# Values of branches B and C in plain float32 column tiles, in place of three float32r products of two-part operands

**Trace summary.** The page is one execution under the profiler, slowest core; times in us unless marked ns, Lnnn a source line. Parts: engine busy times, 40 slices in busy tenths (PEclk is TensorE's granted clock), DMA queues, the critical chain, the costliest instruction groups (busy, mean ns, idle before and its releaser), DMA issues.

```text
span 1277.9 us, 17739 instructions
## 1 busy us (share of the span) xinstructions
PE 1269.3 (99%) x6827; PEld 1084.1 (85%) x6827; DVE 866.6 (68%) x1244; ACT 683.5 (53%) x936; POOL 40.7 (3%) x59
## 2 busy tenths in 40 slices
PE   9999999999999999999999999999999999999997
PEld 7888888888888888888888888888888888888886
DVE  6576667656888775566675666765578887655665
ACT  7454555445766455444554444554477653645444
POOL 0311100000000000000000000000000000000000
PEclk9999999999999999999999999999999999999999
DMA  8698855574645545555455555465556355455551
GB/s 282 224 289 252 252 201 194 198 230 149 214 122 188 185 165 197 192 180 186 175 187 197 197 192 181 156 222 187 184 184 218 124 179 184 181 197 197 197 187 44
DMA packets 59214, 245.08 MB, mean 192 GB/s; under 512 B 21344, under 2 KB 27616, under 8 KB 32408
## 3 DMA queue, kind: packets, MB, share of 16 engines
q1 hardware_dynamic: 58144, 242.54, 54.6%
q10 hardware_dynamic: 984, 1.80, 0.4%
q0 software_dynamic: 32, 0.02, 0.0%
HBM read 239.07 MB, written 5.27 MB: 191 GB/s over the span
## 4 chain that ended last, share of the span: by engine, by line
PE 97%; DMA 1%; POOL 1%; issue 0%; ACT 0%; DVE 0%; SPq 0%; POOLq 0%; DVEq 0%; ACTq 0%
PE bank L756 29%; PE bank L723 16%; PE bank L725 16%; PE bank L724 16%; PE bank L760 15%; PE bank L1066 2%; PE bank L814 1%; PE bank L821 1%; PE bank L1080 1%; DMA raw<-in_stream 1%; PE bank L986 0%; DMA gate<-in_lam 0%; POOL lam_exp L403 0%; POOL bias L424 0%; ACT whi L460 0%
## 5 line engine op out<-in xcount | busy, mean ns | idle before, releaser
L1181 DVE TENSOR_TENSOR wlo<-raw,whi 128x2048 fp32r<-128x2048 f32 x209 | 479.1, 2294 | 274.9 <-ACT whi L460 270.6
L460 ACT ACTIVATE whi<-raw 128x2048 fp32r<-128x2048 f32 x206 | 393.4, 1912 | 229.5 <-PE bank L760 139.9
L756 PE MATMUL bank<-xT,whi 128*128 128x512 f32 x1664 | 414.8, 391 | 0.0
L756 PEld LDWEIGHTS bank<-xT,whi 128*128 128x128 f32 x1664 | 301.8, 188 | 55.3 <-issue 0.5
L760 PEld LDWEIGHTS bank<-xT,wlo 128*128 128x128 f32 x1664 | 220.2, 190 | 12.8
L760 PE MATMUL bank<-xT,wlo 128*128 128x256 f32 x1664 | 224.1, 282 | 0.0
L723 PE MATMUL bank<-whi,xT 128*128 128x512 f32 x432 | 171.6, 397 | 0.0
L725 PE MATMUL bank<-whi,xT 128*128 128x512 f32 x432 | 168.5, 390 | 0.0
L724 PE MATMUL bank<-wlo,xT 128*128 128x512 f32 x432 | 168.4, 390 | 0.0
L723 PE MATMUL bank<-whi,hTh 128*128 128x512 f32 x320 | 124.8, 390 | 0.4 <-DVE hTl L1223 0.4
L724 PE MATMUL bank<-wlo,hTh 128*128 128x512 f32 x320 | 124.5, 389 | 0.0
(11 more groups left out here) (169 smaller groups left out, 1140.2 us busy)
## 6 DMA issues: line engine op xcount, KB each, us to landing
raw<-in_stream SPq DMA_DIRECT2D x209, 1024.0 KB, 4.8
bias<-t_rows SPq DMA_DIRECT2D x24, 256.0 KB, 6.5
bias<-in_rpb SPq DMA_DIRECT2D x16, 256.0 KB, 7.8
masked<-bias SPq DMA_DIRECT2D x8, 512.0 KB, 6.9
bias<-masked SPq DMA_DIRECT2D x8, 512.0 KB, 4.6
raw<-in_stream SPq DMA_DIRECT2D x10, 256.0 KB, 6.5
x<-in_x SPq DMA_DIRECT2D x4, 256.0 KB, 5.0
raw<-in_stream ACTq DMA_DIRECT2D x2, 256.0 KB, 4.0
```

Of the source, the lines that this page charges most:

```text
L460: act.activation(whi[:, s, :], raw[:, s, :], ACT.Copy).then_inc(hi_ready, 1)
L756: return pe.matmul(dst[blk][:, :], whi[:, s, w], xT[:, 4 * a + k, :, :].rearrange("p a s -> p (a s)"), start=start, stop=stop)
L1181: dve.tensor_tensor(wlo[:, s, :], raw[:, s, :], whi[:, s, :].bitcast(F32), ALU.subtract).then_inc(unit_split, 1)
```

**Starting point.**

| what | value |
|---|---|
| median of 3 runs | 1279.23 us (1278.7 to 1279.29) |
| span of the profiled execution | 1277.9 us |
| TensorE (PE) busy | 1269.3 us, 99%, 6827 matmul records |
| VectorE (DVE) busy | 866.6 us, 68% |
| ScalarE (ACT) busy | 683.5 us, 53% |
| DMA | 245.08 MB, mean 192 GB/s |
| granted TensorE clock | 0.9 or more of full speed in all 40 slices |

**Reference program.**

```python
for l in range(2):                                  # DEPTH
    x = x + 0.5 * swiglu(rmsnorm(x), w1, w3, w2)    # 1024 -> 2816 -> 1024
    p = rmsnorm(x) @ w_in                           # q, k, v of A, B, C and three gates
    o_c[h] = P_c[h] @ V_c[h]                        # 8 heads, (256 x 256) @ (256 x 64)
    o_b[h] = P_b[h] @ V_b[h]                        # 8 heads, (256 x 256) @ (256 x 64)
    o_a[h] = attn_a[h] @ V_a[h]                     # 4 heads, (256 x 256) @ (256 x 128)
    x = x + (sum_i sigmoid(g_i) * (o_i @ w_br_i)) @ w_o
    x = x + 0.5 * swiglu(rmsnorm(x), w1b, w3b, w2b)
```

**Patch.** For pairs 0 to 7 of each layer, `turn_probs` leaves its transposes in PSUM as before, and ScalarE copies them once to plain float32 (`pT`). VectorE's `values_to_lo`, ScalarE's copy of V to `vh`, and GpSimd's zeroing of the other head's columns are gone. Values are four plain float32 matmuls with 128x64 weights and 256 moving columns: head m = 0 writes result partitions 0 to 63, m = 1 writes 64 to 127, and the two alternate.

```diff
                             act.wait_ge(probs_turned, n_probs_turned(l, j - 1, m))
-                            act.activation(pTh[:, m, :, :] if j <= 8 else pTa[:, :, :], ...
+                            act.activation(pT[:, m, :, :] if j <= 8 else pTa[:, :, :], ...
-                    if 1 <= j <= 8:
-                        if j > 1:
-                            act.wait_ge(pv_done, l * 12 + j - 1)
-                        act.activation(map_columns(vh[:, :, :]), v_of_pair(j - 1), ACT.Copy).then_inc(v_hi, 1)
...
                 def turn_probs(s):
-                    if 1 <= s <= 8:
-                        pe.wait_ge(pT_split, l * 16 + 2 * s)
-                    elif s:
-                        pe.wait_ge(pT_hi, n_probs_turned(l, s - 1, 0))
+                    if s:
+                        pe.wait_ge(pT_copied, n_probs_turned(l, s - 1, 1 if s <= 8 else 0))
...
                 def values(s):
-                        pe.wait_ge(pT_split, l * 16 + 2 * s + 2)
-                        pe.wait_ge(v_split, l * 8 + s + 1)
+                        pe.wait_ge(pT_copied, n_probs_turned(l, s, 1))
...
-                        for m in range(2):
-                            for kb in range(TILES):
-                                w = slice(kb * P, (kb + 1) * P)
-                                last = three(o_turns(b, blk // 2)[:, blk % 2, :], vh[:, m, w], vl[:, m, w], pTh[:, m, kb, :],
-                                             pTl[:, m, kb, :], m == kb == 0, m == kb == 1)
+                        for kb in range(TILES):
+                            for m in range(2):
+                                d0 = blk * P + DH * m
+                                last = pe.matmul(o_turns(b, blk // 2)[DH * m:DH * m + DH, blk % 2, :], v[:, b, kb, d0:d0 + DH],
+                                                 pT[:, m, kb, :], start=kb == 0, stop=kb == 1)
...
-                def values_to_lo(s):
-                    for m in range(2):
-                        dve.wait_ge(pT_hi, n_probs_turned(l, s, m))
-                        dve.tensor_tensor(pTl[:, m, :, :], bank[4 + m][:, :].rearrange("p (a b) -> p a b", a=2),
-                                          pTh[:, m, :, :].bitcast(F32), ALU.subtract).then_inc(pT_split, 1)
-                    dve.wait_ge(v_hi, l * 8 + s + 1)
-                    dve.tensor_tensor(map_columns(vl[:, :, :]), v_of_pair(s), map_columns(vh[:, :, :].bitcast(F32)),
-                                      ALU.subtract).then_inc(v_split, 1)
...
-                    if 1 <= j <= 8:
-                        values_to_lo(j - 1)
```

More of the change, by code:

```diff
@@ L85 @@
 PER_SLOT = [sum(slot_of(u) == s for u in range(UNITS)) for s in range(SLOTS)]
-def map_columns(ap, other=False):
-    return bass.AP(ap.tensor, ap.offset + (DH if other else 0), [list(ap.ap[0]), [S - DH if other else S + DH, 2], [P, TILES], [1, DH]])
 def bcast(ap, n):
@@ L121, in build @@
         hTl = sb("hTl", [P, 2, S], F32R)
-        vh, vl = hTh, hTl
         hTh_last = sb("hTh_last", [P, 2, S], F32R)
@@ L132, in build @@
         probs = sb("probs", [P, 2, TILES, S])
-        pTh = sb("pTh", [P, 2, TILES, S], F32R)
-        pTl = sb("pTl", [P, 2, TILES, S], F32R)
+        pT = sb("pT", [P, 2, TILES, S])
         o = sb("o", [P, TILES, HEADS_W])
@@ L147, in build @@
         t5_lo = sb("t5_lo", [32, T5_HEADS], F32R)
-        onehot_hi = pTh[0:32, 0, :, :].rearrange("p a b -> p (a b)")
+        onehot_hi = oTh[0:32, 0:2, :].rearrange("p a b -> p (a b)")
         sumsq = sb("sumsq", [P, TILES])
@@ L188, in build @@
                   "pv_done", "o_turned", "t5_product", "y_done", "row_product"))
-        hi_ready, quarter_hi, squared, silu_done, h_hi, v_out, gate_ready, exp_done, pT_hi, v_hi, o_hi, pair_hi = map(
+        hi_ready, quarter_hi, squared, silu_done, h_hi, v_out, gate_ready, exp_done, pT_copied, o_hi, pair_hi = map(
             sem, ("hi_ready", "quarter_hi", "squared", "silu_done", "h_hi", "v_out", "gate_ready", "exp_done",
-                  "pT_hi", "v_hi", "o_hi", "pair_hi"))
+                  "pT_copied", "o_hi", "pair_hi"))
         (unit_split, quarter_ready, quarter_scaled, quarter_split, meansq_ready, pair_split, diag_ready, row_ready, gated, h_split, qk_ready, biased,
-         rden_ready, mixed, normed, pT_split, v_split, o_ready, a_squared, a_mean, a_normed, o_split, branch_read,
+         rden_ready, mixed, normed, o_ready, a_squared, a_mean, a_normed, o_split, branch_read,
          t5_biased, a_premix, branch_added) = map(
             sem, ("unit_split", "quarter_ready", "quarter_scaled", "quarter_split", "meansq_ready", "pair_split", "diag_ready", "row_ready", "gated",
-                  "h_split", "qk_ready", "biased", "rden_ready", "mixed", "normed", "pT_split", "v_split", "o_ready", "a_squared", "a_mean",
+                  "h_split", "qk_ready", "biased", "rden_ready", "mixed", "normed", "o_ready", "a_squared", "a_mean",
                   "a_normed", "o_split", "branch_read", "t5_biased", "a_premix", "branch_added"))
@@ L202, in build @@
             sem, ("ff_diag_ready", "ff_row_product", "ff_row_ready", "ff_ones_set", "half_copied", "summed", "a_scaled", "qk_half", "qk_summed"))
-        pool_pow, rstd_ready, a_rstd_ready, half_set, setup_done, lam_step, bias_masked, zeros_set, ones_set = map(
-            sem, ("pool_pow", "rstd_ready", "a_rstd_ready", "half_set", "setup_done", "lam_step", "bias_masked", "zeros_set", "ones_set"))
+        pool_pow, rstd_ready, a_rstd_ready, half_set, setup_done, lam_step, bias_masked, ones_set = map(
+            sem, ("pool_pow", "rstd_ready", "a_rstd_ready", "half_set", "setup_done", "lam_step", "bias_masked", "ones_set"))
         def n_unit(l, u, i=0):
@@ L266, in n_qk @@
             return l * 24 + b * 8 + c * 4 + blk + 1
-        def v_of_pair(s):
-            return v[:, s // 4, :, s % 4 * P:s % 4 * P + P].rearrange("p t (m d) -> p m t d", m=2)
         def product_banks(j):
@@ L426, in _ @@
                 pool.memset(ones, 1.0).then_inc(ones_set, 1)
-                for part in (vh, vl):
-                    pool.memset(map_columns(part[:, :, :].bitcast(F32), other=True), 0.0).then_inc(zeros_set, 1)
                 pool.wait_ge(a_mean, l + 1)
@@ L672, in _ @@
                             act.wait_ge(probs_turned, n_probs_turned(l, j - 1, m))
-                            act.activation(pTh[:, m, :, :] if j <= 8 else pTa[:, :, :], bank[4 + m][:, :].rearrange("p (a b) -> p a b", a=2),
-                                           ACT.Copy).then_inc(pT_hi, 1)
-                    if 1 <= j <= 8:
-                        if j > 1:
-                            act.wait_ge(pv_done, l * 12 + j - 1)
-                        act.activation(map_columns(vh[:, :, :]), v_of_pair(j - 1), ACT.Copy).then_inc(v_hi, 1)
+                            act.activation(pT[:, m, :, :] if j <= 8 else pTa[:, :, :], bank[4 + m][:, :].rearrange("p (a b) -> p a b", a=2),
+                                           ACT.Copy).then_inc(pT_copied, 1)
                     if j < PAIRS:
@@ L1072, in values @@
                     if b == BA:
-                        pe.wait_ge(pT_hi, n_probs_turned(l, s, 0))
+                        pe.wait_ge(pT_copied, n_probs_turned(l, s, 0))
                         if s == 4 * BA:
@@ L1082, in values @@
                     else:
-                        pe.wait_ge(pT_split, l * 16 + 2 * s + 2)
-                        pe.wait_ge(v_split, l * 8 + s + 1)
+                        pe.wait_ge(pT_copied, n_probs_turned(l, s, 1))
                         if b == BB and blk % 2 == 0:
                             pe.wait_ge(o_split, l * 6 + blk // 2 + 1)
-                        if s == 0:
-                            pe.wait_ge(zeros_set, l * 2 + 2)
-                        for m in range(2):
-                            for kb in range(TILES):
-                                w = slice(kb * P, (kb + 1) * P)
-                                last = three(o_turns(b, blk // 2)[:, blk % 2, :], vh[:, m, w], vl[:, m, w], pTh[:, m, kb, :],
-                                             pTl[:, m, kb, :], m == kb == 0, m == kb == 1)
+                        for kb in range(TILES):
[3 more added lines that the diff above has]
+                                                 pT[:, m, kb, :], start=kb == 0, stop=kb == 1)
                     last.then_inc(pv_done, 1)
```

**Outcome.** The edit saved 0.5% of the run time.

The kernel after takes 1273.03 us, the median of 5 runs (1272.29 to 1273.07), against 1279.15 us for the kernel before on the same chip (1278.7 to 1279.29). The ratio is 0.995, with a 95% interval of 0.9939 to 0.9961. So the change takes off 6.1 us, and the interval allows 5.0 to 7.8.

What follows compares the result with a forecast made beforehand. The prediction took TensorE's matmul stream to bound the kernel: a pair falls from 1.52 to about 1.10 us, a gain of 0.42 to 0.44, times 16 pairs 7 us, giving 1272.3 us in a range of 1268.5 to 1281.

Steps and rivals of the forecast that it cites:

- the length of its matmul stream: Whole kernel, mixing stage too: TensorE bounds it, the chain of waits being 97% PE; a pair goes from 1.52 to about 1.10 us.
- the work taken from VectorE, ScalarE and GpSimd: Work removed from the other engines: claimed to lie off the critical path and given no gain.
- one plain float32 matmul for two passes: Values of a pair: four plain matmuls are eight passes of 0.225 us each, 1.80 us one after the other.
- the column tiles run side by side: Values of a pair: the two heads' column tiles likely overlap, so eight passes take 0.90 us instead of 1.80.
- the alternation of the two heads: Order of a pair's value matmuls: claimed to favour running the column tiles side by side; no separate size given.
- two changes of tiling: Around a pair's values: whole array to column tiles, and the change to the scores' 64-row tiles, about 0.1 us each.
- 0.90 + 0.2: Values of a pair: 0.90 us of overlapped passes plus 0.2 us for changes of tiling, about 1.10 us.
- strongest rival: Values of a pair: column tiles do not overlap, 1.80 + 0.2 us, kernel 1287 us; chance of slower 0.18.

**Why the prediction was right.**

A pair here is two heads of width 64; there are 16 pairs in the two layers, and TensorE works off the values of each pair between the products of two weight units.

- The main cause, shown: the two heads of a pair run side by side in two column tiles of the array, and that more than makes up for plain float32 being the dearer form. With V padded with zeros to 128 columns, so that the same plain float32 products fill the whole array and can't overlap, the kernel took 1284.03 us; with column tiles it takes 1273.03, and before the change 1279.15. Going to plain float32 alone costs about 4.8 us, and running the heads side by side gives back 11.0.
- The prediction said that TensorE bounds the kernel and that what counts is the length of its matmul stream. That held. With the value matmuls exchanged, and the splits of P and V on the other engines and all waits for them left in, the kernel took 1273.5 us: 5.8 of the 6.1 us are there.
- The prediction gave the work taken from VectorE, ScalarE and GpSimd nothing. That was slightly too little. With this work left in, the kernel was 0.3 to 0.5 us slower than the kernel after by the medians, and 1.5 us in the profiled executions. TensorE then stood for 0.7 us waiting for VectorE at the first transposes of branch A, a wait that neither the kernel before nor the one after has, and lost the rest around the transposes too.
- The prediction took one plain float32 matmul for two passes, each as long as a float32r matmul of twice the columns. This held as a rule and was slightly dear in size: it gave 0.225 us for a pass over 256 columns, the step of a 512-column float32r matmul, and with the whole array in use a pass takes 0.215. The Trainium skill, page "FP8 and Floating Point Precision", section "TensorE Precision Notes", says that true float32 goes through the array four times, for the products of high and low parts. The trace shows two records a matmul and not four, 0.43 us in all for 256 columns. That is 3.6 times the 0.12 us of a 256-column float32r matmul, so it is near to the four times of the page.
- The prediction called it likely that the column tiles run side by side. They did. It was inferred from the scores, whose matmuls on two row tiles appear in twos. Issuing each set twice added 13.25 us, 0.83 us a set for eight passes of 0.215, so two ran at a time. The Trainium skill, page "TensorEngine Tiling (Array Packing)", section "When to Use Tiling", gives two column tiles for weights of up to 64 columns. The trace agrees: four slots instead of eight.
- The prediction also held that the alternation of the two heads favours the overlap. It isn't needed: with both matmuls of head 0 ahead of both of head 1 the kernel took 1272.7 us.
- The prediction put two changes of tiling at 0.2 us together, and they came out at about 0.24. Going in cost 0.09 (0.32 us from the last unit product to the values, where 0.23 is its step). A slow first slot and the way out to the scores cost 0.14 to 0.15: the single set of 1.01 us less 0.87 for a set without edges, or less four slots of 0.215. So a pair's cost was foreseen as 0.90 + 0.2 and is about 0.86 + 0.24. That the sum of 1.10 us fell on the 1.10 of the timeline (1.33 less the 0.23 of the product ahead of it) is luck: both terms were off by 0.04 us, in opposite ways.
- A saving of 0.42 us times 16 pairs is 6.7, and the medians show 6.1. From the first transpose of probabilities to the last, the profiled execution before took 725.1 us (308.3 to 1033.4) and the one after 718.2 (307.5 to 1025.7), which makes 6.9. The 0.6 us between 6.7 and 6.1 is inside the interval of the difference (5.0 to 7.8 us) and isn't explained further.
- The range of the forecast, 1268.5 to 1281 us, didn't reach the 1287 us of its own strongest rival, tiles that do not overlap, though a slower kernel was given a chance of 0.18. A range that stood for these chances would have gone higher. The kernel without overlap took 1284.03 us; by estimate, the 3 us less are 1.3 us for the shorter pass (0.215 us for 0.225) and 1.6 us for a change of tiling that this kernel doesn't have.

**What to carry to other kernels.**

When TensorE is the whole chain, count slots of its stream, not matmuls or the busy time of the other engines: here 12 float32r slots of 0.12 us became 4 slots of 0.215 us. Plain float32 costs more than three float32r products on full tiles (1.82 against 1.52 us a set, edges of the way out included), and pays when a 64-wide output lets two products share the array. Look for work that pads an operand with zeros to fill the array: here half of the columns of every weight tile were zeros. And removing side work from an engine off the chain can still be right: VectorE was 86% busy from 330 to 420 us before, and with a shorter matmul stream and the same load it came late, for 0.3 to 0.5 us by the medians and 1.5 us in the profiled executions.

**What the runs showed of the hardware that was not expected.**

- Matmuls on different tiles start out of program order. The three products of a score are issued by three lines of a helper, L706, L707 and L708, first for head 0 on one row tile and then for head 1 on the other. The timeline of the kernel after has them in twos:

```profile
357.16 0.40 PE L706 MATMUL bank<-hTh_last 64*128 64x256 f32 x2
357.39 0.29 PE L707 MATMUL bank<-hTl_last,hTh_last 64*128 64x256 f32 x2
357.51 0.29 PE L708 MATMUL bank<-hTh_last,hTl_last 64*128 64x256 f32 x2
```

So the first product of head 1 starts ahead of the second and third of head 0. With column tiles and both value matmuls of head 0 ahead of both of head 1, the set still began with two records at once and took 1.02 us. The Trainium skill, page "TensorE: Matmul & The Clock Gate", section "The mechanism", says that matmuls start strictly in program order and that it is weight loads that are pulled ahead. The timeline here differs from that, for row tiles and for column tiles; the measurement decides.
- A pass of a plain float32 matmul over 256 columns takes 0.215 us, less than the 0.227 us of a 512-column float32r matmul.
- Going from the whole array to column tiles isn't free: the step ahead of the values grows from 0.23 to 0.32 us, and the first slot takes 0.27 us where the next ones take 0.215.
- The granted clock stood at 0.998 to 0.999 of 2.4 GHz in all runs.
